# Weight split of item 1 moved from VectorE to GpSimd, and the order of work at the head of each feed-forward block

## The chip, the core and the metric

One core of one Trainium2 chip. The kernel is written instruction by instruction for the five engines: TensorE (PE in the profile, its weight loads as PEld), VectorE (DVE), ScalarE (ACT), GpSimd (POOL), and SyncE (SP), which issues the DMAs. The metric is device time in microseconds of one execution; the time before is the median of three runs. Everything is float32, split in the kernel into a high and a low part for TensorE.

## The reference, cut to what matters

Two networks run one after the other. The first (attention, gated delta rule, experts) takes the first 1190 us and is not touched. The second has two layers, and in each layer two feed-forward blocks of this form, with a token mixer between them:

```
def swiglu_ffn(x, w13, w2):
    a, u = jnp.split(x @ w13, 2, axis=-1)
    return (jax.nn.silu(a) * u) @ w2

for l in range(DEPTH_2):                      # 2 layers
    h = layer_norm(ALPHA * h + 0.5 * swiglu_ffn(h, ffn1_w13[l], ffn1_w2[l]), ...)
    h = layer_norm(ALPHA * h + token_mix(h, ...), ...)
    h = layer_norm(ALPHA * h + 0.5 * swiglu_ffn(h, ffn2_w13[l], ffn2_w2[l]), ...)
```

x is 528 tokens by 1024 features, w13 is 1024 x 5504, w2 is 2752 x 1024. So there are four feed-forward blocks in all; in the last of them 512 tokens are enough.

## The kernel before, in words

**Tiles.** The hidden width 2752 is cut into 22 tiles f = 0 to 21 (`FT`). Tiles come in groups of 6, 8 and 8 (`GROUPS`); after each group the part of `@ w2` that it allows (the "down" products, eight feature tiles m) is run. Tokens are taken in two halves of 264.

**Float32 by parts.** Each weight piece is split: ScalarE writes the rounded part `w_hi` (`split_act`, L2641, signals `w_h`), then a second engine writes the rest, `w_lo = raw - w_hi`. Which engine does so is read from the list `ON_VECTOR` (L2154): VectorE (`split_vector`, L2659) or GpSimd (`split_pool`, L2654). TensorE runs three products, high by high, high by low and low by high.

**Sevens.** Tiles 0, 1, 2 and 21 are computed plainly. Tiles f = 3 to 20 (`F_SEVEN`) are computed with seven half-size products in place of eight, by the scheme of Strassen and Winograd; such a tile is called a seven below. A seven has four weight blocks a11, a12, a21, a22 of 128x512 and seven items x = 0 to 6, each split for one product. Items 0, 1 and 5 are blocks as loaded (a11, a12, a22). Items 4, 3, 2 and 6 are sums, made by VectorE in place in the order of `SUMMED`: `weight_sums` makes item 4 (L2674) and item 3 (L2676), `weight_sum_2` makes item 2 over a11 (L2682) once item 0 has been split, `weight_sum_4` makes item 6 over a12 (L2688) once item 1 has been split. Before the change item 1 and the sums are split on VectorE, items 0 and 5 on GpSimd. While TensorE works on seven f, the other engines prepare the items of seven f+1.

**TensorE's order in a seven** (`seven_pe`, L2811): products i = 0 to 6, 12 matmuls each, 84 in all. i = 2 may start only when ScalarE has copied the result of i = 0 out of its bank (the first `kept`, L2905); i = 4 needs the second `kept` (result after i = 2), i = 5 the third, i = 6 the fourth. ScalarE's order in a seven (`seven`, L2911) mixes these copies with the splits of the next seven's items (`step(x)` splits item x), with the activation of the first token half (L2943), and with the gate of the previous tile (`second_half_gate` L2909, `gate_copy` L2900). VectorE adds (L3033, L3041, L3043), multiplies gate by up (`gated`, L3015) and writes the low part of the gated tile (`gate_low`, L3010).

**Head of a block.** The products of the first seven need sums of token blocks as well: `hidden_sums` (VectorE, L2779 to L2785, four instructions of 128x1056), their high parts (`hidden_sums_high`, ScalarE, L2796) and low parts (`hidden_sums_low`, VectorE, L2807). Before the change all three run at f = 0, ahead of the splits of the pieces 4 and 5 (tile 2's weights) and of the first activation (L2978) on ScalarE, and ahead of the first gating (L3070) on VectorE.

The order on each engine is the order of the code; engines meet only in semaphores. Weights arrive by SyncE's DMAs in two slots of 2 MB; a slot is reloaded when all its pieces are split on both engines (L3590).

Of the kernel before, what the change touches and what calls it, by code (L numbers as in the profile page):

```python
# [12 lines left out]
ACT = mybir.ActivationFunctionType  # L13
# [29 lines left out]
FT = -(-DFF // P)  # L43
# [2061 lines left out]
SUMMED = {4: 1, 3: 2, 2: 3, 6: 4}  # L2105
# [45 lines left out]
S_FFN2 = NS - S_FFN  # L2151
assert eighth % 8 == 0
assert len(CSIZE) == LAYC
ON_VECTOR = [p[4] is not None and p[4][1] in (1, *SUMMED) for p in PIECES]  # L2154

PARS, NPAR = offsets({k: np.zeros((1, n)) for k, n in [
    ("ln_g", 24), ("ln_b", 24), ("pool_scale", 2), ("conv_db", 2), ("conv_g", 2), ("conv_b", 2), ("gn", 4), ("dw", 2 * CW),
# [3 lines left out]
def second_block(E):  # L2161
# [467 lines left out]
    def split_act(act, l, i):  # L2629
        if l == NL - 1 and i >= NS:  # L2630
            return
        c, raw, hi, _ = piece(i)
        landed(act, l, c)
        occupant = next((x for x in range(i - 1, -1, -1) if eighths(x) & eighths(i)), None)
        if occupant is not None and (l is not None or i > 3):
            product_done, n = last_product[occupant]
            product_done.wait(act, l, n)
        f, x = PIECES[i % NS][4] or (0, 0)
        if x in SUMMED:
            ws_sb.wait(act, l, 4 * f + SUMMED[x])  # L2640
        nc.scalar.activation(hi, raw, ACT.Copy).then_inc(w_h.sem, 1)  # L2641

# [107 lines left out]
    def seventh(w, f):  # L2750
        return w * NSEVEN + f - F_SEVEN[0]
# [20 lines left out]
    def g_full(f, f0):  # L2772
        return g_32[:, f - f0, :]
# [114 lines left out]
    def ffn_act(act, l, w):  # L2888
        i = w * S_FFN2
        fin = final(l, w)  # L2890
        downs = [[i + 6 + 7 * sum(x in F_SEVEN for x in range(f0 + nf)) + (f0 + nf == FT) + DK * g + m for m in range(DK)]
                 for g, (f0, nf) in enumerate(GROUPS)]

        def item(f, x):
            split_act(act, l, FIRST_ITEM[seventh(w, f)] + x)

        def gate_copy(f, f0):
            g_sb.wait(act, l, w * FT + f + 1)
            src = g_full(f, f0) if f in F_SEVEN else gs[:, f % 2, :]
            nc.scalar.activation(toks(g_hi[:, f - f0, :], fin), toks(src, fin), ACT.Copy).then_inc(gh_sb.sem, 1)  # L2900

        def kept(f, x, to, b):
            s = seventh(w, f)
            sv_ps.wait(act, l, 7 * s + x)
            nc.scalar.activation(to, PS[:, 4 * (f % 2) + b, 0:width(fin)], ACT.Copy).then_inc(sv_sb.sem, 1)  # L2905

        def second_half_gate(f, f0):
            sv_ps.wait(act, l, 7 * seventh(w, f) + 7)
            nc.scalar.activation(g_full(f, f0)[:, tokens_of(1, fin)], PS[:, 4 * (f % 2), 0:width(fin)], ACT.Silu).then_inc(sl_sb.sem, 1)  # L2909

        def seven(g, f0, nf, f):  # L2911
            alone = f == f0 + nf - 1 or f + 1 not in F_SEVEN
            more = downs[g]
            if not alone:
                after = [[(item, f + 1, x)] for x in range(7)]
            elif f + 1 < FT - 1:
                after = [[], [], [(split_act, act, l, more[0])], [], [(split_act, act, l, more[1])], [], [(split_act, act, l, more[2])]]
            else:
                after = [[], [], [], [], [(split_act, act, l, more[0] - 1)], [], [(split_act, act, l, more[0])]]

            def step(x):
                for call, *args in after[x]:
                    call(*args)

            followed = f > f0
            h0, h1 = tokens_of(0, fin), tokens_of(1, fin)
            if f == F_SEVEN[0]:
                item(f, 6)
            elif followed:
                second_half_gate(f - 1, f0)  # L2930
            step(0)
            if f == F_SEVEN[0]:
                gl_sb.wait(act, l, w * FT + f - 1)
            kept(f, 1, gs[:, 1, 0:width(fin)], 0)
            step(1)
            if followed:
                gate_copy(f - 1, f0)
            if f == F_SEVEN[0]:
                gl_sb.wait(act, l, w * FT + f)
            kept(f, 3, gs[:, 0, h0], 0)  # L2940
            step(2)
            c11_sb.wait(act, l, seventh(w, f) + 1)
            nc.scalar.activation(g_full(f, f0)[:, h0], g_full(f, f0)[:, h0], ACT.Silu)  # L2943
            step(3)
            kept(f, 4, gs[:, 1, LH:LH + width(fin)], 1)
            step(4)
            kept(f, 5, gs[:, 0, h1], 0)
            step(5)
            step(6)
            if alone:  # L2950
                second_half_gate(f, f0)
                split_act(act, l, more[3 if f + 1 < FT - 1 else 1])
                gate_copy(f, f0)

        for g, (f0, nf) in enumerate(GROUPS):
            for f in range(f0, f0 + nf):
                n = w * FT + f
                if f in F_SEVEN:
                    seven(g, f0, nf, f)
                    continue  # L2960
                if f == 0:
                    scale_res(act, l, 2 * w - 1)
                    hidden_sums_high(act, l, w, fin)
                    split_act(act, l, i + 4)
                    split_act(act, l, i + 5)
                    if w == 0:
                        nc.scalar.drain()
                        act.dma_start(par, A["par"][l:l + 1, :, :].rearrange("a p n -> (a p) n")).then_inc(par_in.sem, 16)
                elif f == 1:
                    item(3, 0)  # L2970
                    item(3, 1)
                elif f == FT - 1:
                    split_act(act, l, downs[g][2])
                up_ps.wait(act, l, w * UP + min(2 * f + 1, UP))
                if f >= 2:
                    gl_sb.wait(act, l, n - 1)
                if f < FT - 1:
                    nc.scalar.activation(toks(gs[:, f % 2, :], fin), sums(4 * (f % 2), fin), ACT.Silu).then_inc(sl_sb.sem, 1)  # L2978
                else:
                    nc.scalar.activation(toks(gs[64:128, f % 2, :], fin), sums(4, fin)[0:64], ACT.Silu).then_inc(sl_sb.sem, 1)  # L2980
                if f == 2:
                    item(3, 4)
                    item(3, 5)
                if f != 2:
                    gate_copy(f, f0)
                if f == 1:
                    item(3, 2)
                    item(3, 3)
            for x in range(4 if g < len(GROUPS) - 1 else 3, DK):
                split_act(act, l, downs[g][x])  # L2990
            if g < len(GROUPS) - 1:
                for x in range(7):
                    item(f0 + nf, x)
# [5 lines left out]
    def ffn_dve(dve, l, w):  # L2999
# [17 lines left out]
        def seven(f0, nf, f):  # L3017
# [4 lines left out]
                weight_sums(dve, l, s + 1)  # L3022
            if followed:
                gated(f - 1, f0)
            elif f == F_SEVEN[0]:
                gate_low(f - 1, f0)
                low_item(f, 6)
            if not alone:
                low_item(f + 1, 1)
                weight_sum_2(dve, l, s + 1)  # L3030
            sv_ps.wait(dve, l, 7 * s + 2)
            sv_sb.wait(dve, l, 4 * s + 1)
# [17 lines left out]
        for g, (f0, nf) in enumerate(GROUPS):  # L3050
            for f in range(f0, f0 + nf):
                n = w * FT + f
                if f in F_SEVEN:
                    seven(f0, nf, f)
                    continue
                if f == 0:
                    hidden_sums(dve, l, w, fin)
                    hidden_sums_low(dve, l, w, fin)
                    weight_sums(dve, l, seventh(w, 3))
                elif f == 1:  # L3060
                    low_item(3, 1)
                    weight_sum_2(dve, l, seventh(w, 3))
                    weight_sum_4(dve, l, seventh(w, 3))
                elif f == 2:
                    low_item(3, 2, 3, 4)
                up_ps.wait(dve, l, w * UP + min(2 * f + 2, UP))
                sl_sb.wait(dve, l, n + 1)
                x = gs[:, f % 2, :]
                if f < FT - 1:
                    nc.vector.tensor_tensor(toks(x, fin), toks(x, fin), sums(4 * (f % 2) + 2, fin), ALU.mult).then_inc(g_sb.sem, 1)  # L3070
                else:
                    nc.vector.tensor_tensor(toks(x[0:64], fin), toks(x[64:128], fin), sums(4, fin)[64:128], ALU.mult)
                    nc.vector.drain()
                    nc.vector.tensor_tensor(toks(x[64:128], fin), toks(x[64:128], fin), sums(4, fin)[64:128], ALU.mult).then_inc(g_sb.sem, 1)
                if f != 2:
                    gate_low(f, f0)

            def evacuate(m, h=None, apart=4):
                if g == 0:
# [9 lines left out]
            if g < len(GROUPS) - 1:  # L3089
# [2 lines left out]
                    evacuate(m)  # L3092
                weight_sums(dve, l, seventh(w, f))
                evacuate(5)
                low_item(f, 1)
                weight_sum_2(dve, l, seventh(w, f))
                weight_sum_4(dve, l, seventh(w, f))
                low_item(f, 2, 3)
# [706 lines left out]
```

## Time and profile before

| | |
|---|---|
| median of 3 runs | 3148.46 us (3147.40 to 3149.73) |
| the profiled execution, its own time | 3148.46 us |
| its span, first to last instruction | 3146.7 us |
| TensorE busy | 3042.6 us, 97% |
| VectorE / ScalarE / GpSimd busy | 1706.9 / 1140.1 / 979.3 us |
| mean granted TensorE clock | 0.991 |
| starts of the four feed-forward blocks (`hidden_sums`) | 1193.3, 1797.6, 2172.1, 2776.7 us |

Times in rows are microseconds from the start of the span. A busy share over the whole span says little here, since VectorE is nearly full in the sevens and nearly idle in the down products.

### The profile page before, as it was taken

How to read it: one execution, taken by the hardware profiler on the slowest of the kernel's cores; microseconds unless marked ns; L12 is line 12 of the kernel's file. 1: busy time of each engine (PE TensorE's matmuls, PEld its weight loads, DVE VectorE, ACT ScalarE, POOL GpSimd, SP SyncE). 2: the span in 40 equal slices, each digit the busy share in tenths (PEclk: the TensorE clock that was granted, in tenths of full speed). 3: DMA queues.
4: the chain of work that ended last, by engine and by line, in shares of the span. 5: the costliest groups of instructions: out<-in, count | busy, mean ns of one | idle time of the engine just before them, and what ended most of it. 6: DMA issues, size and time to landing. Idle time of an engine off the chain costs nothing. (4 is left out here: it accounts for less than half of the span.)

```text
span 3146.7 us, 57288 instructions
## 1 busy us (share of the span) xinstructions
PE 3042.6 (97%) x23846; PEld 2483.9 (79%) x23846; DVE 1706.9 (54%) x2678; ACT 1140.1 (36%) x2208; POOL 979.3 (31%) x699
## 2 busy tenths in 40 slices
PE   7999999989999989999999999999999999999998
PEld 4465578644444439999999999999999999888896
DVE  3153855641122147758474569466686556377583
ACT  2041422110000026435524545346453443364453
POOL 1020256300000014232564432344332356343322
PEclk9999999999999999999999999999999999999998
DMA  7540100239999972222231122321322222112221
GB/s 317 190 160 30 54 3 3 97 143 428 428 428 428 429 295 87 95 108 79 91 108 54 55 95 81 108 101 60 109 106 89 95 81 81 55 68 108 108 74 54
DMA packets 37772, 439.03 MB, mean 140 GB/s; under 512 B 5910, under 2 KB 6678, under 8 KB 11542
## 3 DMA queue, kind: packets, MB, share of 16 engines
q1 hardware_dynamic: 36088, 434.24, 35.3%
q8 instruction: 178, 2.92, 0.4%
q10 hardware_dynamic: 1444, 1.36, 0.1%
q14 instruction: 62, 0.51, 0.0%
HBM read 432.70 MB, written 2.10 MB: 138 GB/s over the span
## 5 line engine op out<-in xcount | busy, mean ns | idle before, releaser
L2654 POOL TENSOR_TENSOR w_lo<-low,w_hi 128x512 fp32r<-128x512 f32 (+4 forms) x310 | 632.7, 2045 | 1549.0 <-ACT w_hi L2641 1544.1
L2641 ACT ACTIVATE w_hi<-low 128x512 fp32r<-128x512 f32 (+3 forms) x670 | 492.7, 744 | 525.2 <-PE PS L2704 288.1
L2836 PE MATMUL PS<-t_hi,w_hi 128*128 128x264 f32 (+1 forms) x1152 | 333.3, 289 | 12.6 <-ACT low L2905 9.6
L2836 PE MATMUL PS<-t_hi,w_lo 128*128 128x264 f32 (+1 forms) x1152 | 327.6, 284 | 0.0
L2836 PE MATMUL PS<-t_lo,w_hi 128*128 128x264 f32 (+1 forms) x1152 | 326.6, 283 | 0.0
L2659 DVE TENSOR_TENSOR w_lo<-low,w_hi 128x512 fp32r<-128x512 f32 x360 | 242.8, 692 | 7.3 <-ACT w_hi L2641 6.8
L2836 PE MATMUL PS<-h_hi,w_lo 128*128 128x264 f32 (+1 forms) x864 | 245.3, 284 | 0.0
L2836 PE MATMUL PS<-h_lo,w_hi 128*128 128x264 f32 (+1 forms) x864 | 244.8, 283 | 0.0
L2836 PE MATMUL PS<-h_hi,w_hi 128*128 128x264 f32 (+1 forms) x864 | 244.6, 283 | 0.0
L2704 PE MATMUL PS<-g_hi,w_hi 128*128 128x264 f32 x1056 | 231.9, 287 | 5.9 <-DVE g_lo L3010 5.9
L2836 PEld LDWEIGHTS PS<-t_hi,w_hi 128*128 128x128 f32 x1152 | 217.4, 189 | 24.8 <-ACT low L2905 24.3
L2704 PE MATMUL PS<-g_lo,w_hi 128*128 128x264 f32 x1056 | 229.2, 284 | 0.0
L1909 PE MATMUL PS<-arena 128*64 128x512 f32 x1024 | 223.1, 593 | 0.2 <-DMA arena<-wts_dram 0.2
L2704 PE MATMUL PS<-g_hi,w_lo 128*128 128x264 f32 x1008 | 218.8, 285 | 0.0
L2836 PEld LDWEIGHTS PS<-t_lo,w_hi 128*128 128x128 f32 x1152 | 217.7, 189 | 0.0
L2836 PEld LDWEIGHTS PS<-t_hi,w_lo 128*128 128x128 f32 x1152 | 216.9, 188 | 0.0
L3086 DVE SCALAR_TENSOR_TENSOR high<-PS,high 128x528 f32<-128x528 f32 (+1 forms) x84 | 59.1, 704 | 286.9 <-PE PS L2704 204.2
L2704 PE MATMUL PS<-h_hi,w_hi 128*128 128x264 f32 x928 | 203.3, 289 | 4.7 <-ACT low L2978 4.5
L2704 PE MATMUL PS<-h_lo,w_hi 128*128 128x264 f32 x928 | 200.0, 286 | 0.0
L2704 PE MATMUL PS<-h_hi,w_lo 128*128 128x264 f32 x928 | 200.0, 286 | 0.0
L1909 PEld LDWEIGHTS PS<-arena 128*64 128x64 f32 x1024 | 79.0, 137 | 141.2 <-issue 139.7
L2704 PEld LDWEIGHTS PS<-g_hi,w_hi 128*128 128x128 f32 x1056 | 170.5, 189 | 9.4 <-DVE g_lo L3010 7.1
(435 smaller groups left out, 6565.7 us busy)
## 6 DMA issues: line engine op xcount, KB each, us to landing
arena<-wts_dram SPq DMA_DIRECT2D x108, 2048.0 KB, 18.1
low<-wts_dram SPq DMA_DIRECT2D x70, 2048.0 KB, 7.8
arena<-wmod_dram SPq DMA_DIRECT2D x9, 2048.0 KB, 7.9
low<-wts_dram SPq DMA_DIRECT2D x12, 1536.0 KB, 6.4
arena<-na_bias_dram SPq DMA_DIRECT2D x16, 512.0 KB, 3.6
arena<-x_dram SPq DMA_DIRECT2D x2, 2048.0 KB, 8.2
high<-tab_dram SPq DMA_DIRECT2D x1, 2225.0 KB, 25.4
low<-wts_dram SPq DMA_DIRECT2D x2, 1024.0 KB, 5.4
```

The lines of the kernel that those rows point to most:

```text
L1909: last = nc.tensor.matmul(PS[a:b, 2 + 2 * j + half, :], xe[:, k, j * CAP:(j + 1) * CAP], w[:, x, k % 4, :], start=(k == 0), stop=(k == DK ...
L2641: nc.scalar.activation(hi, raw, ACT.Copy).then_inc(w_h.sem, 1)
L2654: nc.gpsimd.tensor_tensor(lo, raw, hi.bitcast(F32), ALU.subtract).then_inc(w_lp.sem, 1)
L2659: nc.vector.tensor_tensor(lo, raw, hi.bitcast(F32), ALU.subtract).then_inc(w_lv.sem, 1)
L2704: mm = nc.tensor.matmul(bank(b, h), w[wi], halves(x[xi])[:, h, :], **ends)
L2836: last = nc.tensor.matmul(PS[:, b, 0:n], wt[wi][:, k, :], xs[xi], start=(i in (0, 1, 3) and k == 0 and j == 0), stop=(k == 3 and j == 2), ...
L3086: nc.vector.scalar_tensor_tensor(toks(res[:, m, :], fin), sums(2 * (m % apart), fin), 0.5, toks(res[:, m, :], fin), ALU.mult, ALU.add).the ...
```

## The change

Three edits. First, item 1 leaves `ON_VECTOR`: 72 splits (18 sevens in 4 blocks) go from VectorE to GpSimd, and the calls `low_item(..., 1)` go away. Second, in a seven ScalarE now splits item 2 of the next seven and activates the first half ahead of the second `kept`. Third, the head of a block is reordered: `hidden_sums` and its high parts come after the gating of tile 0, `hidden_sums_low` and `weight_sum_2` and `weight_sum_4` of seven 3 come at tile 2, and tile 2's own gate copy, gate low part and item 6 stand at tile 2.

```
-ON_VECTOR = [p[4] is not None and p[4][1] in (1, *SUMMED) for p in PIECES]
+ON_VECTOR = [p[4] is not None and p[4][1] in SUMMED for p in PIECES]
...
-            followed = f > f0
+            followed = f > f0 and f - 1 in F_SEVEN
             h0, h1 = tokens_of(0, fin), tokens_of(1, fin)
-            if f == F_SEVEN[0]:
-                item(f, 6)
-            elif followed:
+            if followed:
                 second_half_gate(f - 1, f0)
             step(0)
-            if f == F_SEVEN[0]:
-                gl_sb.wait(act, l, w * FT + f - 1)
             kept(f, 1, gs[:, 1, 0:width(fin)], 0)
             step(1)
             if followed:
                 gate_copy(f - 1, f0)
+            step(2)
+            c11_sb.wait(act, l, seventh(w, f) + 1)
+            nc.scalar.activation(g_full(f, f0)[:, h0], g_full(f, f0)[:, h0], ACT.Silu)
             if f == F_SEVEN[0]:
                 gl_sb.wait(act, l, w * FT + f)
             kept(f, 3, gs[:, 0, h0], 0)
-            step(2)
-            c11_sb.wait(act, l, seventh(w, f) + 1)
-            nc.scalar.activation(g_full(f, f0)[:, h0], g_full(f, f0)[:, h0], ACT.Silu)
             step(3)
...  ScalarE, tiles 0 to 2
                 if f == 0:
                     scale_res(act, l, 2 * w - 1)
-                    hidden_sums_high(act, l, w, fin)
                     split_act(act, l, i + 4)
                     split_act(act, l, i + 5)
...
-                if f != 2:
-                    gate_copy(f, f0)
-                if f == 1:
+                gate_copy(f, f0)
+                if f == 0:
+                    hidden_sums_high(act, l, w, fin)
+                elif f == 1:
                     item(3, 2)
                     item(3, 3)
+                elif f == 2:
+                    item(3, 6)
...  VectorE, a seven
             if followed:
                 gated(f - 1, f0)
-            elif f == F_SEVEN[0]:
-                gate_low(f - 1, f0)
-                low_item(f, 6)
             if not alone:
-                low_item(f + 1, 1)
                 weight_sum_2(dve, l, s + 1)
...  VectorE, tiles 0 to 2
-                if f == 0:
-                    hidden_sums(dve, l, w, fin)
+                if f == 2:
                     hidden_sums_low(dve, l, w, fin)
-                    weight_sums(dve, l, seventh(w, 3))
-                elif f == 1:
-                    low_item(3, 1)
                     weight_sum_2(dve, l, seventh(w, 3))
                     weight_sum_4(dve, l, seventh(w, 3))
-                elif f == 2:
                     low_item(3, 2, 3, 4)
...
-                if f != 2:
-                    gate_low(f, f0)
+                gate_low(f, f0)
+                if f == 0:
+                    hidden_sums(dve, l, w, fin)
+                    weight_sums(dve, l, seventh(w, 3))
+                elif f == 2:
+                    low_item(3, 6)
```

The same `low_item(f, 1)` is also dropped between two groups.

## Rows read from the trace of the kernel before

**Rows 1.** Who waited for whom, all blocks: us in total, times, longest us.
```profile
PEld PS L2836 <- ACT low L2905: 24.3, 57, 1.9
...
PE PS L2704 <- ACT low L2978: 4.5, 2, 2.5
PE PS L2701 <- ACT low L2978: 2.6, 1, 2.6
```
**Rows 2.** Timeline of VectorE in a seven: start us, us, line, out<-in.
```profile
1339.33 0.42 DVE L3043 TENSOR_TENSOR low<-PS,low 128x264 f32<-128x264 f32 x1
...
1340.43 0.69 DVE L2674 TENSOR_TENSOR low<-low 128x512 f32<-128x512 f32 x1
1341.22 1.61 DVE L2676 TENSOR_TENSOR low<-low 128x512 f32<-128x512 f32 x1
1342.92 0.71 DVE L3015 TENSOR_TENSOR high<-high,low 128x528 f32<-128x528 f32 x1
...
1344.33 0.69 DVE L2682 TENSOR_TENSOR low<-low 128x512 f32<-128x512 f32 x1
...
1348.48 1.53 DVE L3041 TENSOR_TENSOR low<-low 128x264 f32<-128x264 f32 x1
1349.94 0.42 DVE L3043 TENSOR_TENSOR low<-PS,low 128x264 f32<-128x264 f32 x1
```
**Rows 3.** Timeline of GpSimd in the same seven.
```profile
1340.54 1.74 POOL L2654 TENSOR_TENSOR w_lo<-low,w_hi 128x512 fp32r<-128x512 f32 x1 [1.43 <-ACT w_hi L2641]
```
**Rows 4.** Timeline of ScalarE in the same seven, in brackets the idle time before.
```profile
1344.21 0.38 ACT L2905 ACTIVATE low<-PS 128x264 f32<-128x264 f32 x1
1345.13 0.63 ACT L2641 ACTIVATE w_hi<-low 128x512 fp32r<-128x512 f32 x1 [0.54 <-DVE low L2682]
1345.67 0.41 ACT L2943 ACTIVATE high<-high 128x264 f32<-128x264 f32 x1
...
1346.51 0.37 ACT L2905 ACTIVATE low<-PS 128x264 f32<-128x264 f32 x1
```
**Rows 5.** Timeline of TensorE, first matmul of product i = 5, one seven earlier.
```profile
1336.31 0.39 PE L2836 MATMUL PS<-t_hi,w_hi 128*128 128x264 f32 x1 [0.15 <-ACT low L2905]
```
**Rows 6.** Timelines of GpSimd and VectorE, two GpSimd pieces back to back.
```profile
1822.63 3.00 POOL L2654 TENSOR_TENSOR w_lo<-low,w_hi 128x512 fp32r<-128x512 f32 x2 [6.07 <-ACT w_hi L2641]
```
```profile
1824.57 1.60 DVE L2676 TENSOR_TENSOR low<-low 128x512 f32<-128x512 f32 x1
```
**Rows 7.** Timelines of ScalarE and VectorE, first seven of the second group.
```profile
1288.24 0.39 ACT L2905 ACTIVATE low<-PS 128x264 f32<-128x264 f32 x1 [0.28 <-PE PS L2836]
```
```profile
1291.37 0.69 DVE L2682 TENSOR_TENSOR low<-low 128x512 f32<-128x512 f32 x1
```
**Rows 8.** Timeline of ScalarE, head of the second block.
```profile
1801.59 4.08 ACT L2796 ACTIVATE t_hi<-low 128x1056 fp32r<-128x1056 f32 x5
1805.58 1.99 ACT L2641 ACTIVATE w_hi<-low 128x1024 fp32r<-128x1024 f32 x2
...
1808.89 0.61 ACT L2978 ACTIVATE low<-PS 128x528 f32<-128x528 f32 x1
```
**Rows 9.** Timeline of VectorE, head of the second block.
```profile
1797.57 1.26 DVE L2779 TENSOR_TENSOR low<-low 128x1056 f32<-128x1056 f32 x1 [2.95 <-POOL h_lo L2590]
...
1802.80 6.98 DVE L2807 TENSOR_TENSOR t_lo<-low,t_hi 128x1056 fp32r<-128x1056 f32 x5
```
**Rows 10.** Timeline of TensorE, head of the second block to its first seven.
```profile
1809.64 0.36 PE L2704 MATMUL PS<-h_hi,w_hi 128*128 128x264 f32 x1 [2.03 <-ACT low L2978]
...
1821.44 0.29 PE L2836 MATMUL PS<-h_hi,w_hi 128*128 128x264 f32 x1
...
1824.35 0.29 PE L2836 MATMUL PS<-t_hi,w_hi 128*128 128x264 f32 x1
...
1830.69 0.39 PE L2836 MATMUL PS<-t_hi,w_hi 128*128 128x264 f32 x1 [1.70 <-ACT low L2905]
```
**Rows 11.** Busy time by stretch, third block's head: us, PE busy (matmuls), granted clock.
```profile
2185.00:2187.00 2.00, 2.00 (x11) 0.50 0.00 0
```

More of the change, by code:

```diff
@@ L2637, in split_act @@
             product_done.wait(act, l, n)
-        f, x = PIECES[i % NS][4] or (0, 0)
-        if x in SUMMED:
+        if ON_VECTOR[i % NS]:
+            f, x = PIECES[i][4]
             ws_sb.wait(act, l, 4 * f + SUMMED[x])
@@ L3094, in ffn_dve @@
                 evacuate(5)
-                low_item(f, 1)
                 weight_sum_2(dve, l, seventh(w, f))
```

## The prediction

> **What bounds the kernel now.** I read the page first (TensorE busy 97% of the span), then the waits of TensorE, then the timelines of all engines over one seven and over the head of a block. In the waits the reader is to see that little is left to gain in this part: weight loads of the sevens waited 24.3 us for ScalarE's copies (the `kept` of L2905), and the matmuls 4.5 + 2.6 = 7.1 us for the first activation of a block, in three of the four blocks [rows 1]. Nothing else in the four blocks that the change touches exceeds a few us.
>
> In a seven TensorE's own pace follows from the 24 matmuls between 1821.44 and 1824.35, 2.91 us or 0.121 us each [rows 10]: 84 of them are 10.2 us. The real period is longer, from 1339.33 to 1349.94, 10.6 us, and over it VectorE runs one instruction behind the other [rows 2]. So VectorE sets the period in the sevens and TensorE loses 0.4 us in each, at product i = 5 [rows 5]. The path is: `weight_sum_2` (L2682) ends at 1345.02, ScalarE, which had waited for it, splits item 2 (1345.13), activates (1345.67), splits item 3, copies at 1346.51 to 1346.88, and i = 5 starts [rows 4].
>
> The second thing to see is VectorE's two long rows. L2676 and L2674 are the same operation on the same shape, yet take 1.61 and 0.69 us; L3041 takes 1.53 where L3043, as wide, takes 0.42 [rows 2]. GpSimd's piece was issued at 1340.54 and recorded for 1.74 us, to 1342.28; L2676 ended at 1342.83, 0.55 later [rows 2, 3]. So an instruction of VectorE with both inputs in SBUF and one of GpSimd do not run together. Two pieces back to back took 3.00 us, and the L2676 issued at 1824.57 ended at 1826.17, again 0.54 after GpSimd at 1825.63 [rows 6]: VectorE gets one turn between two pieces and is then held again. A piece alone holds VectorE some 1.3 us (1.74 less the 0.45 it waited for L2674 to finish reading). The two pieces per seven cost VectorE 0.92 + 1.11 = 2.0 us of its 10.6.
>
> The Trainium skill says the same in its page SBUF — State Buffer, section Who interferes with whom: a VectorE instruction with two SBUF inputs contends with a GpSimd instruction that reads SBUF, and the later one blocks fully. The trace agrees (1.61 against 0.69 us); by that rule the sum is the one below, without it the change would be the faster rival further down.
>
> **Edit 1, item 1 to GpSimd.** VectorE sheds one split, 0.61 us of pitch, in each seven; GpSimd takes up a piece of 1.3 us right behind item 0. I walk one period, with W the end of L2682 as zero. ScalarE: split of item 2 from 0.11, activation 0.65, the second `kept` (edit 2) 0.97 to 1.35. TensorE starts i = 4 at S = 1.40. Then i = 4 ends 1.46 later, plus 0.2 for the signal: the fourth `kept` runs 3.07 to 3.46. Item 6's split needs i = 5 done, 4.58 to 5.21; item 0's needs the gate of the second half after i = 6, 6.28 to 6.91; `kept` of i = 0 at 7.46, item 1's split 7.75 to 8.38. VectorE: everything to L3041 fits as before (3.5), L3043 must wait for i = 5 (4.55), item 6's low part 5.30 to 5.97, L2674 6.06 to 6.75, L2676 6.85 to 7.54. GpSimd's item 0, ready at 6.99, gets its turn at 7.42 and holds until 8.71; L3015, issued at 7.63, ends at 9.28. Item 1 is ready at 8.46, so it takes the next turn, 9.15 to 10.44, and holds L2682 of the next seven, which ends at 10.99. The period goes from 10.6 to 11.0. It is the shed 0.6 against a hold of 1.0 on the instruction that releases ScalarE. `weight_sum_4`, which now waits for GpSimd's item 1, finds it done at 10.44: no cost. Bounds: 10.6 if the new hold falls where VectorE waits anyway, 11.3 if the full 1.3 is added to 10.6 less 0.6.
>
> Each block has 1 + 6 + 5 = 12 such steps from seven to seven, the first seven's own being counted next; 48 in all. 48 x 0.38 = **18 us** (0 to 33).
>
> **Edit 2, the second copy behind item 2.** The copy that frees TensorE's i = 4 ran at 1344.21, before L2682 had ended; now it waits for it [rows 4]. i = 4 stands one product (1.46 us) earlier in TensorE's order than i = 5, which bound before. In the first seven of a group no lag has built up. In the second group, `kept` of i = 0 at 1288.24 puts TensorE's start at 1286.57 and i = 4 at 1292.4; L2682 ended at 1292.06 [rows 7], with the hold of edit 1 (item 0's and 1's pieces around L2674 and L2676) 1292.39, so i = 4 starts at 1293.8, 1.4 late, where i = 5 was 0.1 late before. 1.3 us twice in a block, 8 x 1.3 = **10 us** (without the hold 1.0 each, 8 us). Inside a group this lag is kept, not paid again.
>
> **Edit 3, the head of a block.** I walk the second block; ScalarE is free of its residual scaling at 1801.6 in both versions [rows 8]. After: pieces 4 and 5 to 1803.6, table load and activation of tile 0 end at 1805.5 (before 1809.50). TensorE's wait of 2.0 us at 1809.64 [rows 10] is gone: it starts tile 2 at 1807.4 and its first seven at 1819.1, where it started at 1821.44. But `hidden_sums`, which ran hidden from 1797.57 [rows 9], now waits for the gating of tile 0 and for GpSimd's pieces 4 and 5 (1024 columns each, 2.4 us by twice the piece of 512, from 1802.7 to 1807.6): 4 x 1.35 us (1.26 and the drain), 1808.1 to 1813.4. Its high parts follow each sum, to 1814.5; items 0 and 1 to 1815.6; activation of tile 1 to 1816.1; VectorE gates, ScalarE copies to 1817.5, `gate_low` to 1818.3. Now comes `hidden_sums_low`, 4.8 us when nothing holds it (6.98 with GpSimd beside it [rows 9]), to 1823.0, and only then `weight_sum_2`, 1823.8. Behind its signal ScalarE stands with item 2: split 2 and 3, activation of tile 2, items 4 and 5, to 1826.5; VectorE's low parts 2 to 4 and the gating 1827.3; gate copy 1828.0, item 6, item 0 of the next seven 1829.1, and then the first `kept` at 1829.4. TensorE has finished i = 0 and i = 1 at 1822.0 and stands 7.4 us, where i = 2 started at 1824.35. Next late is `weight_sum_2` of seven 4: item 6's low part 1829.4, two sums with GpSimd's items 0 and 1 between them, 1833.65; i = 4 at 1835.05, i = 5 at 1836.5. Before, i = 5 started at 1830.69 [rows 10]. Net 5.8 us later, the 2.0 saved included. The other blocks by the same walk from their own scaling ends: 5.8, 5.6, 5.8. Sum **23 us**. Bounds: 10 if the sums of seven 4 are ready by then, so that only the lateness of i = 2 counts beside the 1.8 us that i = 5 waited before (4 x about 2.6), and 30 with the clock below.
>
> The clock: behind a stop of 2.5 us in the third block the granted clock was 0.50, 1.2 GHz, at 2185 to 2187 [rows 11]: at least 1 us of work lost in those 2 us. After a stop of 7.4 us I expect the same and take 3 us at half clock, an estimate, so i = 2 and i = 3 end 1.5 us later; that lies inside the wait for i = 4 (2.65). Uncovered it is 4 x 1.5 = 6 us.
>
> At nothing: item 1 between groups (VectorE and GpSimd idle there for several us in each down product); SyncE's slots, freed a few us later at most, are needed three sevens on.
>
> **Sum.** 18 + 10 + 23 = 51 us on the profiled execution's own 3148.46 us (span 3146.7 and 1.8 around it), which is also the median: about 3200 us, 1.6% slower.
>
> **Rivals.**
> - The hold is hidden, the period stays at 10.6: only the orders cost, 8 + 23 = 31, 3180 us. For it: VectorE gains 0.5 to 1 us of waiting per seven in my walk. Against: the hold lands on L2682 itself. It shows as L3015 or L3043 waiting while L2682 stays at 0.69.
> - The head costs nothing, as the hidden sums find room: 18 + 10, less the 7 us of rows 1, about 3170 us. Against: ScalarE's order puts item 2 ahead of the first `kept`.
> - Faster: relief of VectorE decides. With its 10.6 less 0.6 below TensorE's 10.2, the 48 steps give back 0.4 each, 19 us, and the head its 7: 3122 us. It needs GpSimd's pieces to fall wholly into VectorE's waits and the head to be free; from a period above 10.6 on it is lost. The change does do what it says in one respect, the 2 us stops of L2978 go.
> - Worse: period 11.3 and the clock uncovered, 33 + 10 + 30, about 3222 us.
>
> **Numbers.** A difference of 0.2% (6 us) is about what a measurement of this kernel can tell from none. Chances: forecast (3188 to 3212) 0.56, hidden hold 0.14, free head 0.08, worse 0.12, faster 0.07, and 0.03 for a mixture that ends within 0.2%. So slower 0.90, the same 0.03, faster 0.07. The range runs from the free head to past the worst, 3170 to 3225.
>
> **What would show it.** Period of L3043 in the middle of a group 11.0 us; L2682 recorded at about 1.6 us in place of 0.69; the wait of TensorE at i = 4, with i = 5 unheld; waits of L2836 for L2905 up from 24 to some 85 us (per block 7.4 and about 1.5 at the head, 12 x 0.8, 2 x 1.4); none for L2978; a stop of 7 us in each first seven. I am wrong if the period is at or under 10.6, or if the first `kept` of seven 3 comes within 3 us of the end of i = 0.

## The result, and the profile after

| | before | after |
|---|---|---|
| median | 3148.15 us (4 runs, 3147.40 to 3149.73) | 3198.09 us (4 runs, 3197.02 to 3201.87) |
| span of the profiled execution | 3146.7 us | 3196.7 us |
| VectorE / GpSimd busy | 1706.9 / 979.3 us | 1660.3 / 1088.8 us |
| mean granted TensorE clock | 0.991 | 0.987 |

The change costs 49.9 us: a ratio of 1.0161, 95% interval 1.0143 to 1.0178. Lines from 2925 on have moved a little: the gating of a seven is L3013 (was L3015), the last addition L3037 (was L3043), the activation of the first half L2936, the gating of tiles 0 to 2 L3059.

Waits of TensorE in the changed kernel, us in total, times, longest, weight loads first:
```profile
PEld PS L2836 <- ACT low L2905: 81.6, 64, 8.4
...
```
```profile
PE PS L2836 <- ACT low L2905: 38.7, 58, 1.3
PE PS L2836 <- DVE w_lo L2659: 29.5, 4, 8.2
```
They answer to [rows 1]. The 24.3 us have become 81.6, nearly one wait in each of the 72 sevens, and four long stops have come up. Their matmul is put down to a low part on VectorE; that low part was there first, and the longest wait of the weight load beside it, 8.4 us, names ScalarE's copy, which came last. Nothing waits for the first activation of a block any more.

VectorE in a seven of the second group, changed kernel (start, us, line, out<-in):
```profile
1347.24 0.43 DVE L3037 TENSOR_TENSOR low<-PS,low 128x264 f32<-128x264 f32 x1 [0.62 <-PE PS L2836]
...
1349.52 0.69 DVE L2676 TENSOR_TENSOR low<-low 128x512 f32<-128x512 f32 x1
1350.30 1.62 DVE L3013 TENSOR_TENSOR high<-high,low 128x528 f32<-128x528 f32 x1
1352.02 1.62 DVE L2682 TENSOR_TENSOR low<-low 128x512 f32<-128x512 f32 x1
...
1358.26 0.43 DVE L3037 TENSOR_TENSOR low<-PS,low 128x264 f32<-128x264 f32 x1 [0.62 <-PE PS L2836]
```
GpSimd in the same seven, items 0 and 1 back to back:
```profile
1349.69 3.39 POOL L2654 TENSOR_TENSOR w_lo<-low,w_hi 128x512 fp32r<-128x512 f32 x2 [1.66 <-ACT w_hi L2641]
```
ScalarE, in the same seven:
```profile
1353.75 0.63 ACT L2641 ACTIVATE w_hi<-low 128x512 fp32r<-128x512 f32 x1 [1.14 <-DVE low L2682]
1354.28 0.41 ACT L2936 ACTIVATE high<-high 128x264 f32<-128x264 f32 x1
1354.60 0.37 ACT L2905 ACTIVATE low<-PS 128x264 f32<-128x264 f32 x1
```
The period is 11.02 us, 1347.24 to 1358.26 (10.6 in [rows 2]). Two instructions in succession are held to 1.62 us: L3013 while GpSimd does item 0, L2682 while it does item 1. ScalarE stands 1.14 us for that sum, then splits item 2 and activates, and only then makes the copy that frees TensorE. VectorE now has free time: at 60 of the 72 additions L3037 it waits for TensorE, 0.62 us in the rows above. It is no longer full, and the kernel is slower.

TensorE in the same group: i = 4 of its first seven and of the next ones, with the idle time before.
```profile
1299.98 0.39 PE L2836 MATMUL PS<-t_hi,w_hi 128*128 128x264 f32 x1 [1.18 <-ACT low L2905]
1310.97 0.39 PE L2836 MATMUL PS<-t_hi,w_hi 128*128 128x264 f32 x1 [0.54 <-ACT low L2905]
1321.99 0.39 PE L2836 MATMUL PS<-t_hi,w_hi 128*128 128x264 f32 x1 [0.53 <-ACT low L2905]
```
The head of the second block, ScalarE:
```profile
1836.64 1.15 ACT L2641 ACTIVATE w_hi<-low 128x512 fp32r<-128x512 f32 x2 [6.39 <-DVE low L2682]
...
1841.77 0.37 ACT L2905 ACTIVATE low<-PS 128x264 f32<-128x264 f32 x1
```
VectorE there:
```profile
1820.72 1.25 DVE L2779 TENSOR_TENSOR low<-low 128x1056 f32<-128x1056 f32 x1
...
1830.92 4.83 DVE L2807 TENSOR_TENSOR t_lo<-low,t_hi 128x1056 fp32r<-128x1056 f32 x5
1835.84 0.69 DVE L2682 TENSOR_TENSOR low<-low 128x512 f32<-128x512 f32 x1
...
1839.45 0.70 DVE L3059 TENSOR_TENSOR low<-low,PS 128x528 f32<-128x528 f32 x1
```
TensorE there, i = 2 and i = 4 of seven 3:
```profile
1842.19 0.59 PE L2836 MATMUL PS<-t_hi,w_hi 128*128 128x264 f32 x1 [7.16 <-DVE w_lo L2659]
...
1847.71 0.39 PE L2836 MATMUL PS<-t_hi,w_hi 128*128 128x264 f32 x1 [0.72 <-ACT low L2905]
```
And stretches of 2 us there (us, TensorE busy, matmuls, granted clock, DMA share, GB/s):
```profile
1840.00:1842.00 2.00, 0.00 (x0) 0.50 0.00 0
1842.00:1844.00 2.00, 1.81 (x8) 0.50 0.44 86
1844.00:1846.00 2.00, 2.00 (x12) 0.54 0.92 356
1846.00:1848.00 2.00, 1.28 (x11) 1.00 0.81 344
```
The order is that of the walk in the prediction: the hidden sums stand behind the gate, their low parts (4.83 us) behind tile 1, and the first copy of seven 3 comes at 1841.77. TensorE stops for 7.16 us, and the granted clock is at 0.50 (1.2 GHz) when it resumes, until just before 1846. The products i = 2 and i = 3 took 1847.71 less 0.72 less 1842.19, 4.80 us, against 2.91 at full clock.

### The profile page after: what moved, and what is told of

Same layout as the page of the kernel before. It is cut to its first block, busy times and chain, and to the rows that moved or that the text cites. A ratio compares the mean times of both kernels' runs of the same rounds, so it can differ in the third digit from the quotient of the medians.

```text
span 3196.7 us, 57284 instructions
## 1 busy us (share of the span) xinstructions
PE 3044.7 (95%) x23846; PEld 2485.2 (78%) x23846; DVE 1660.3 (52%) x2606; ACT 1149.1 (36%) x2208; POOL 1088.8 (34%) x771
## 4 chain that ended last, share of the span: by engine, by line
PE 43%; DVE 12%; ACT 5%; issue 2%; DVEq 1%; ACTq 0%
PE PS L2704 20%; PE PS L2836 11%; PE PS L2701 4%; DVE high L3013 3%; DVE low L2682 3%; PE PS L2715 2%; ACT w_hi L2641 2%; PE PS L3216 2%; DVE low L2674 1%; DVE low L2676 1%; PE PS L2300 1%; DVE w_lo L2659 1%; DVE g_lo L3008 1%; PE PS L3251 1%; ACT low L2905 1%
## 5 line engine op out<-in xcount | busy, mean ns | idle before, releaser
L2654 POOL TENSOR_TENSOR w_lo<-low,w_hi 128x512 fp32r<-128x512 f32 (+4 forms) x382 | 742.1, 1953 | 1489.7 <-ACT w_hi L2641 1484.8
L2836 PE MATMUL PS<-t_hi,w_hi 128*128 128x264 f32 (+1 forms) x1152 | 337.6, 293 | 68.2 <-ACT low L2905 38.7
L2836 PE MATMUL PS<-t_hi,w_lo 128*128 128x264 f32 (+1 forms) x1152 | 330.9, 287 | 0.0
L2836 PE MATMUL PS<-t_lo,w_hi 128*128 128x264 f32 (+1 forms) x1152 | 330.2, 287 | 0.0
L2836 PEld LDWEIGHTS PS<-t_hi,w_hi 128*128 128x128 f32 x1152 | 221.4, 192 | 81.6 <-ACT low L2905 81.6
L2836 PE MATMUL PS<-h_hi,w_lo 128*128 128x264 f32 (+1 forms) x864 | 244.9, 283 | 0.0
L2836 PE MATMUL PS<-h_lo,w_hi 128*128 128x264 f32 (+1 forms) x864 | 244.4, 283 | 0.0
L2836 PE MATMUL PS<-h_hi,w_hi 128*128 128x264 f32 (+1 forms) x864 | 244.4, 283 | 0.0
L2836 PEld LDWEIGHTS PS<-t_lo,w_hi 128*128 128x128 f32 x1152 | 221.6, 192 | 0.0
L2836 PEld LDWEIGHTS PS<-t_hi,w_lo 128*128 128x128 f32 x1152 | 220.8, 192 | 0.0
L2659 DVE TENSOR_TENSOR w_lo<-low,w_hi 128x512 fp32r<-128x512 f32 x288 | 191.9, 687 | 23.2 <-ACT w_hi L2641 23.1
```

Of the source, the lines that this page charges most:

```text
L2654: nc.gpsimd.tensor_tensor(lo, raw, hi.bitcast(F32), ALU.subtract).then_inc(w_lp.sem, 1)
L2659: nc.vector.tensor_tensor(lo, raw, hi.bitcast(F32), ALU.subtract).then_inc(w_lv.sem, 1)
L2836: last = nc.tensor.matmul(PS[:, b, 0:n], wt[wi][:, k, :], xs[xi], start=(i in (0, 1, 3) and k == 0 and j == 0), stop=(k == 3 and j == 2), ...
```

## Experiments

Each ratio is to the kernel before, run on the same chip beside it, with a 95% interval. An interval is about 5 us to either side, so the difference of two such runs is known only to about 7 us. Where a smaller one matters below, it is read from the traces.

### The three edits, each alone

The first is the kernel before with item 1 out of `ON_VECTOR` and no other edit.

> The kernel before with edit 1 alone: item 1 split on GpSimd, ScalarE's order and the head of a block as before. My theory (GpSimd's piece holds VectorE): by the walk of the prediction with the second copy in its old place, VectorE is still the bound, sheds 0.6 and is held 1.0 more per seven, so the period of L3043's successor in the middle of a group goes from 10.6 to 11.0 us, TensorE still waits at product i = 5, and the kernel is 18 to 22 us slower, about 3168 us. Rival (the piece falls into VectorE's waits): period 10.6 or less, 3148 us within 3. Rival (relief): period 10.2, about 3130 us.

Measured: 3167.19 us, ratio 1.0066 (1.0049 to 1.0083), +20.2. VectorE:
```profile
1342.53 0.42 DVE L3042 TENSOR_TENSOR low<-PS,low 128x264 f32<-128x264 f32 x1
...
1344.42 1.61 DVE L2676 TENSOR_TENSOR low<-low 128x512 f32<-128x512 f32 x1
1346.12 1.62 DVE L3015 TENSOR_TENSOR high<-high,low 128x528 f32<-128x528 f32 x1
1347.83 0.69 DVE L2682 TENSOR_TENSOR low<-low 128x512 f32<-128x512 f32 x1
...
1353.44 0.42 DVE L3042 TENSOR_TENSOR low<-PS,low 128x264 f32<-128x264 f32 x1
```
The period is 10.91, where 11.0 was expected, and VectorE has no gap: three instructions are held in each seven (L3040 too) instead of two. Here the new hold lands on the gating, not on L2682. The price in the period is about 0.3 us with the old order of copies (10.61 to 10.92 in most steps) and with the new one (10.71 in the next run, 11.02 with both edits). That makes 15 us over the 48 steps. Some 3 us more lie between the groups: from the last addition of one group to the first of the next it takes 0.3 us longer each time (47.15 against 46.84 and 60.34 against 60.01 in the first block). The rest of the 20 is at the heads of the blocks.

The second is the kernel before with the second copy behind item 2 and the activation:
```
-            kept(f, 3, gs[:, 0, h0], 0)
             step(2)
             c11_sb.wait(act, l, seventh(w, f) + 1)
             nc.scalar.activation(g_full(f, f0)[:, h0], g_full(f, f0)[:, h0], ACT.Silu)
+            kept(f, 3, gs[:, 0, h0], 0)
```

> The kernel before with edit 2 alone: ScalarE splits item 2 and activates the first half ahead of the second copy. My theory: TensorE's wait moves from i = 5 to i = 4 and it loses 1.0 us more once in the first seven of each chain, 8 to 12 times in all, while the period stays at VectorE's 10.6: 8 to 11 us slower, about 3157 us. Rival (the copy sets the period): 1 us more in each of 60 sevens, 3200 us or more. Rival (order is free): 3148 us.

Measured: 3163.70 us, ratio 1.0057 (1.0041 to 1.0074), +16.7: twice the lower end of what was expected. TensorE:
```profile
1291.54 0.39 PE L2836 MATMUL PS<-t_hi,w_hi 128*128 128x264 f32 x1 [0.87 <-ACT low L2905]
1302.26 0.39 PE L2836 MATMUL PS<-t_hi,w_hi 128*128 128x264 f32 x1 [0.21 <-ACT low L2905]
1312.97 0.39 PE L2836 MATMUL PS<-t_hi,w_hi 128*128 128x264 f32 x1 [0.21 <-ACT low L2905]
```
The loss at the start of a group is there (0.87 us), but so are two that I had left out: the period is 10.7, not 10.6, in three of the four blocks, and VectorE now waits for TensorE and ScalarE in it (36 steps x 0.1 = 4 us), and at the heads of the four blocks i = 4 waits 1.38, 2.73, 2.28 and 1.64 us, where in the kernel before i = 5 waited 0.45, 1.70, 0.45 and 0.77. With 8 x 0.87 = 7 us at the starts of groups and 5 us more at the heads these make 16 of the 16.7.

The third is the new head alone, with item 1 on VectorE and the old order in a seven:

> The kernel before with edit 3 alone: the head of each block as changed, item 1 still on VectorE, the old order of copies. My theory: the 2 us stops for the first activation go, stops of about 7 to 8 us in each first seven come (split between products i = 1 and i = 2, since item 1's low part now also stands behind the low parts of the hidden sums): 20 to 24 us slower, about 3170 us. Rival (hidden sums find room): 3141 us.

Measured: 3169.82 us, ratio 1.0077 (1.0060 to 1.0093), +22.8, with the period at 10.6. TensorE stops in each first seven as expected, at i = 1 for 2.12 to 3.77 us and at i = 2 for 3.39 to 4.66. Alone the three come to 59.7 us, together to 49.9. The next two runs look for the 10 us between.

### The changed kernel with one edit taken back

Without edit 3 (edits 1 and 2 remain, the head as before):

> The changed kernel without edit 3 (item 1 on GpSimd and the second copy behind item 2, the head of a block as before). By the prediction's sum the head is worth 23 us of the 51: 3175 to 3178 us. By the runs of the edits alone (20, 17 and 23 us, sum 60 against 51 together) the overlap of 9 us lies somewhere: if it lies between edits 1 and 2 (both lengthen the same period), this run is at 3147 + 28 = 3175 us with a period of 11.0; if edits 1 and 2 add in full (37 us, 3184 us), the overlap lies at the head, where edit 3's late first copy covers the late i = 4 of edit 2.

Measured: 3185.05 us, ratio 1.0129 (1.0112 to 1.0146), +37.7, and not the 3175 to 3178 us of the prediction's sum. So edits 1 and 2 add in full (20.2 + 16.7 = 36.9) and the overlap lies at the head. TensorE, i = 4 of the first seven of the block and of the second group:
```profile
1225.35 0.59 PE L2836 MATMUL PS<-t_hi,w_hi 128*128 128x264 f32 x1 [2.84 <-ACT low L2905]
```
```profile
1295.60 0.39 PE L2836 MATMUL PS<-t_hi,w_hi 128*128 128x264 f32 x1 [1.18 <-ACT low L2905]
```
With the old head the late copy of edit 2 stops TensorE at each first seven for 2.84, 2.14, 1.87 and 3.59 us, 10.4 in all. In the changed kernel the stop of 7 us at i = 2 comes just ahead and leaves 0.72 us in the second block, 0.49 in the fourth and nothing in the others. The 9 us between are about the 10 looked for. Edit 3 on top of the others is worth 12 us, not 23.

Without edit 2 (the old order of the second copy, edits 1 and 3 remain):

> The changed kernel with the second copy ahead of item 2 again, as it was before (edits 1 and 3 remain). If edit 2 costs in the changed kernel what the prediction gave it (10 us): 3188 us. If it costs what it did alone (17 us): 3181 us. If edit 1's longer hold covers it in the period (10.9 us with edit 1 alone against 11.0 with all), it is worth 48 x 0.1 and the first sevens' part only: 3190 to 3194 us, period 10.9.

Measured: 3186.85 us, ratio 1.0127 (1.0112 to 1.0143), +39.5, so 10.4 us less than the whole change. It is what the prediction gave to edit 2 (10 us), though by its interval the time alone does not rule out the 17 us that edit 2 costs alone. The traces say where the difference lies: alone edit 2 adds 5 us of waits at the heads, in the changed kernel the waits at i = 4 there are 1.2. The period without it is 10.9.

### What makes the stop at the head

Two runs move parts of edit 3. The first swaps two steps of VectorE at tile 2:
```
                 if f == 2:
-                    hidden_sums_low(dve, l, w, fin)
                     weight_sum_2(dve, l, seventh(w, 3))
                     weight_sum_4(dve, l, seventh(w, 3))
+                    hidden_sums_low(dve, l, w, fin)
                     low_item(3, 2, 3, 4)
```

> The changed kernel with one swap on VectorE at tile 2: the weight sums of items 2 and 6 of seven 3 stand ahead of the low parts of the hidden sums instead of behind them. So the sum that ScalarE's split of item 2 waits for ends 4.8 us earlier. Theory A (the first copy of seven 3 is late because ScalarE stands behind that sum, as the prediction put it): the stop of TensorE, 7.2 us in the second block, shrinks by most of 4.8 us, and four blocks give back 10 to 19 us: 3179 to 3188 us. Theory B (it is late because VectorE has the low parts of the hidden sums, three low parts of items and only then the gating of tile 2, for which ScalarE's gate copy ahead of the first copy waits): only ScalarE's share of 0.3 us between them goes, the stop stays at 6.8 to 7.2 us and the time at 3195 to 3198 us. From the profile of the changed kernel B is the likelier: VectorE works without a gap from the low parts to the gating but for 0.24 us.

Measured: 3202.14 us, ratio 1.0175 (1.0158 to 1.0192). That is 4 us over the changed kernel and above both ranges, but the intervals overlap. VectorE, ScalarE, and TensorE's i = 2:
```profile
1833.64 5.89 DVE L2807 TENSOR_TENSOR t_lo<-low,t_hi 128x1056 fp32r<-128x1056 f32 x5
...
1841.26 0.69 DVE L3059 TENSOR_TENSOR low<-low,PS 128x528 f32<-128x528 f32 x1
```
```profile
1834.60 1.14 ACT L2641 ACTIVATE w_hi<-low 128x512 fp32r<-128x512 f32 x2
1841.99 0.64 ACT L2900 ACTIVATE g_hi<-low 128x528 fp32r<-128x528 f32 x1 [6.24 <-DVE low L3059]
```
```profile
1844.00 0.59 PE L2836 MATMUL PS<-t_hi,w_hi 128*128 128x264 f32 x1 [7.78 <-DVE w_lo L2659]
```
ScalarE got item 2's sum early and was through with its splits at 1835.7, and then stood 6.24 us for the gating of tile 2: theory B for the wait. TensorE's stop did not shrink; it is 7.78 us against 7.16, and some 0.6 us longer in each of the four blocks. Whatever order VectorE takes, its work ahead of that gating is the same, but GpSimd's piece of item 5 now fell into the hidden sums' low parts (5.89 us against 4.83).

The second puts the four hidden sums and the first weight sums back to the start of tile 0, with the low parts still at tile 2:

> The changed kernel with the four hidden sums and the weight sums of seven 3 back at the start of tile 0 on VectorE, where they run beside ScalarE's residual scaling; the low parts stay at tile 2 and ScalarE's order is not touched. Theory (the sums' 5.4 us are moved into the open by edit 3, and this is a part of the 7.2 us stop that is separate from the low parts): the high parts run right behind the gate copy of tile 0, 1819.7 to 1823.8 on the clock of the changed kernel instead of to 1827.2, the activation of tile 1 comes some 3.2 us earlier, and with it all that follows: stop 4 us, 4 x 3.2 = 13 us back, 3185 us. Rival (the low parts alone, behind tile 1's gate, make the stop; the sums were in free time): 3195 to 3200 us.

Measured: 3194.29 us, ratio 1.0147 (1.0130 to 1.0164): 4 us under the changed kernel, which the intervals don't separate, and not 13. VectorE, then TensorE's i = 2, in the second block:
```profile
1815.78 2.72 DVE L2674 TENSOR_TENSOR low<-low 128x512 f32<-128x512 f32 x1
1818.60 2.71 DVE L2676 TENSOR_TENSOR low<-low 128x512 f32<-128x512 f32 x1
```
```profile
1841.54 0.59 PE L2836 MATMUL PS<-t_hi,w_hi 128*128 128x264 f32 x1 [6.44 <-DVE w_lo L2659]
```
With the hidden sums early, the weight sums meet GpSimd's pieces of 1024 columns and take 2.72 us each instead of 0.69, and the gating of tile 0 behind them comes 2.9 us later (1821.23; 1818.36 in the changed kernel). What the move gave was lost to that hold in three of the four blocks, whose stops are 6.44, 6.79 and 7.56 us. The first block shows the move without it. There the pieces came after the weight sums:
```profile
1199.14 0.69 DVE L2674 TENSOR_TENSOR low<-low 128x512 f32<-128x512 f32 x1
```
```profile
1225.45 0.59 PE L2836 MATMUL PS<-t_hi,w_hi 128*128 128x264 f32 x1 [3.26 <-ACT low L2905]
```
The stop is 3.26 us instead of 6.45. i = 2 starts at 1225.45, against 1225.39 in the changed kernel, although ScalarE's scaling began 2.75 us later (1192.74 against 1189.99). So the open sums cost about 3 us in a block, as the theory had it, and the theory missed the hold that moving them brings. About half of the stop is left then, with the low parts behind tile 1. No run moved them alone in the changed kernel; the next run, which has them behind tile 0 on the kernel before, waits 0.70 us there.

The good half of edit 3, the early first activation, was tried on the kernel before: ScalarE activates tile 0 before the hidden sums' high parts, VectorE gates it before their low parts, and all else stays.

> The kernel before with one thing reordered at the head of each block: on ScalarE the first activation (the one TensorE waits for) stands ahead of the high parts of the hidden sums, and on VectorE the low parts of the hidden sums stand behind the gating of tile 0 (the sums themselves stay where they were). My theory (an early activation is worth what TensorE waited for it, if nothing else is made late): TensorE's waits on the first activation, 4.5 + 2.6 us, go, and with them the half clock behind the stops, 1 us or so each: 7 to 12 us faster, 3135 to 3140 us. Rival (the head is as full as the changed kernel showed, and any delay of the low parts stops the first seven): the activation's waits go, but new waits of the sevens' matmuls for low parts appear at the first seven and take it all back, 3146 to 3155 us.

Measured: 3144.48 us, ratio 0.9994 (0.9985 to 1.0003): no difference that can be told. The stops at the first activation are gone, but TensorE:
```profile
1821.03 0.39 PE L2836 MATMUL PS<-t_hi,w_hi 128*128 128x264 f32 x1 [0.70 <-ACT low L2905]
```
```profile
1827.79 0.39 PE L2836 MATMUL PS<-t_hi,w_hi 128*128 128x264 f32 x1 [1.68 <-ACT low L2905]
```
A new wait of 0.70 us at i = 2 has come up, and i = 5 waits 1.68 as it did before ([rows 10], 1.70). That start is 2.90 us earlier than before's, but this block began 1.95 us earlier (L2779 at 1795.62 against 1797.57); of the 2.03 us stop taken away, 0.95 is left. Over the four blocks the matmuls' waits of L2836 for L2905 rose from 9.6 to 14.4 us, which takes back 4.8 of the 7.1.

### The opposite of edit 1

If holding VectorE is what a piece on GpSimd costs, fewer pieces there should help. First item 5 too goes to VectorE:
```
-ON_VECTOR = [p[4] is not None and p[4][1] in (1, *SUMMED) for p in PIECES]
+ON_VECTOR = [p[4] is not None and p[4][1] in (1, 5, *SUMMED) for p in PIECES]
```

> The kernel before with the opposite of edit 1: item 5 too is split on VectorE, so that GpSimd keeps one piece per seven. If a GpSimd piece holds VectorE for longer than VectorE needs for the piece itself, VectorE takes 0.6 us more work and loses 1.1 us of holding: its period falls from 10.6 to about 10.1, under TensorE's 10.2, the waits of L2836 for L2905 nearly vanish and the kernel is 15 to 20 us faster, about 3130 us. Rival (VectorE's load alone counts): period 11.2, some 29 us slower, about 3177 us.

Measured: 3136.05 us, ratio 0.9959 (0.9945 to 0.9973), -11. VectorE:
```profile
1339.70 0.69 DVE L2674 TENSOR_TENSOR low<-low 128x512 f32<-128x512 f32 x1
1340.48 1.73 DVE L2676 TENSOR_TENSOR low<-low 128x512 f32<-128x512 f32 x1
...
1349.92 0.69 DVE L2674 TENSOR_TENSOR low<-low 128x512 f32<-128x512 f32 x1
```
The period is 10.22, TensorE's own, so no more is to be had inside a group. The gain is under the 15 to 20 expected, though the interval (8.5 to 17 us) reaches into that. Inside the groups the loss is gone: the weight loads of L2836 waited 24.3 us for L2905 in the kernel before, some 19 of it in the 48 steps, which were 10.6 us long. Now they wait 11.8 us, 12 times, and all 12 are in the first sevens of the groups, where it was 5 us before. i = 5 of the first seven of the second group, which did not wait before:
```profile
1295.19 0.39 PE L2836 MATMUL PS<-t_hi,w_hi 128*128 128x264 f32 x1 [0.49 <-ACT low L2905]
```
VectorE has item 5's low part to write ahead of the sums there. So 19 us were won in the steps and some 6 given back at the starts, and that is what the expectation left out.

With the early activation as well:

> The kernel before with item 5 also split on VectorE (GpSimd keeps item 0 alone in the sevens) and with the earlier first activation of the run beside this one. If the two gains are independent: 11 us from item 5 and 7 to 12 from the head, 3124 to 3130 us. Rival: VectorE, which now makes item 5's low part in the head too, has no room there, and the sum is no more than the 11 us of item 5 alone, 3134 to 3138 us. The period of a seven is 10.2 us by both.

Measured: 3131.89 us, ratio 0.9954 (0.9941 to 0.9968). It lies between what the two theories gave, and its interval is nearly that of item 5 alone, so no gain from the early activation is shown here.

Then all seven items on VectorE, which leaves GpSimd with nothing in the sevens:

> The kernel before with all seven items of each seven split on VectorE, so that GpSimd has no piece at all in the sevens. Theory of taking turns (a piece on GpSimd holds VectorE for about 1.0 us beyond its own work, the split costs VectorE 0.61 to 0.78): VectorE gets 0.3 to 0.4 us freer still than with items 1 and 5, TensorE's own 10.2 us stay the period, no row of the sevens' sums is longer than 0.7 us, and the time is 3130 to 3137 us, like the 3136 us with item 5 alone moved, or a few us better where the first sevens of a group waited for held sums. Rival (VectorE has no room for a seventh split, GpSimd's help is needed): period 10.4 to 10.8, 3145 to 3165 us.

Measured: 3130.87 us, ratio 0.9948 (0.9931 to 0.9964). The page's busy times, and VectorE:
```profile
PE 3027.5 (97%) x23846; PEld 2478.3 (79%) x23846; DVE 1663.9 (53%) x2822; ACT 1148.3 (37%) x2208; POOL 764.3 (24%) x555
```
```profile
1338.74 0.69 DVE L2676 TENSOR_TENSOR low<-low 128x512 f32<-128x512 f32 x1
...
1346.46 0.43 DVE L3043 TENSOR_TENSOR low<-PS,low 128x264 f32<-128x264 f32 x1 [0.36 <-PE PS L2836]
```
VectorE has 144 instructions more than in the kernel before (2822 against 2678) and is busy 43 us less (1663.9 against 1706.9); it even waits for TensorE, 0.36 us in this seven. No sum in the group is held. The interval overlaps that of item 5 alone (0.9945 to 0.9973), so a further gain over it isn't shown.

Last, that with the early activation:

> The kernel before with all seven items of each seven on VectorE, and the first activation of each block early as in the run that tried it alone. If what each alone gave adds (17 us from the items, 3 to 4 us from the activation): 3127 us, and no wait of TensorE on the first activation. Rival: VectorE, which has two more low parts of items to write at tiles 1 and 2, is late there with the gating, the wait only moves on to the first seven, and the time is that of the items alone, 3131 us or a few us more.

Measured: 3127.22 us, ratio 0.9940 (0.9926 to 0.9954), the best of all, 19 us under the kernel before. Its interval overlaps that of the run without the early activation, so the 3 us between them aren't shown, and most of the 19 are the items'. The waits on the first activation are gone, but those for ScalarE's copies have grown, from 7.4 us (9 times) with all items alone:
```profile
PE PS L2836 <- ACT low L2905: 11.4, 12, 2.3
```

## Why the prediction was right, and where it was not

- **Edit 1.** The period was put at 11.0 and is 11.02 (10.88 in the last block, where it was 10.55), with L2682 held to 1.62 us. That makes 36 x 0.41 + 12 x 0.33 = 19 us against 18. The walk had edit 2 in it, though: edit 1's own share of the period is 0.3 us, 15 us, and edit 2's 0.1. Alone edit 1 cost 20.2, some 3 of it between the groups, which the prediction put at nothing. The mechanism, an extra turn of GpSimd that costs VectorE more than the split it sheds, is shown from both sides: one more piece a seven on GpSimd +20, one fewer -11, two fewer -17 us, each with an interval that leaves out no change.
- **Edit 2.** Its term held in the sum: 1.18 us at the start of a group against 1.3, and 10.4 us when taken back against 10. Part of that agreement is luck: the prediction had the whole price at the starts of groups and said that inside a group the lag is not paid again, yet the period is 0.1 us longer with the edit. That it costs 17 alone was missed in the expectation; the price depends on what stops TensorE just ahead.
- **Edit 3.** The stop at i = 2 was put at 7.4 us; it is 6.45, 7.16, 7.62 and 8.24 in the four blocks. In the second block i = 5 starts at 1849.29; taking off the 12.75 us by which its scaling ends later (1814.34 against 1801.59) gives 1836.54, where the walk had 1836.5. Net 5.9, and 5.7 in each of the three others by the same reading: 23 us. This is the lateness with all three edits in, and the walk was made so; it is not the price of edit 3, which is 12 us when taken back. Of the reasons given, "behind its signal ScalarE stands with item 2" did not decide: the swap at tile 2 took that wait away and the stop stayed. What decides is VectorE's work ahead of the gating of tile 2: the open sums, some 3 us, and the low parts, 4.83 us, whose share is read from the trace and was not tried alone.
- **The clock.** Half clock was expected after the stop, with 1.5 us lost inside the wait for i = 4. In the second block the loss was 4.80 - 2.91 = 1.9 us, and the wait shrank from the 2.65 of the walk to 0.72; in the first and third nothing of it is left. Yet i = 4 starts 5.50 to 5.52 us after i = 2 in all four, when ScalarE's copy releases it. The cover was there, as said, but was nearly used up.
- **The sum.** 19 + 8 x 1.1 + 23 = 51 us by the trace after, 51 forecast, 49.9 measured. As prices of edits its parts were off: edits 1 and 2 together cost 37.7 us, not 28, and edit 3 on top of them 12, not 23, since at the heads edit 2's late copy and edit 3's late first copy stop the same engine. The waits of L2836 were put at 85 us and are 81.6.
- **The rivals.** "Hidden hold" is out by the period; "free head" by the stops of 6.45 to 8.24 us and the 12 us of the run without edit 3; "faster" by its own condition, though its idea was right the other way round: relief of VectorE does pay, and here it comes from taking pieces away from GpSimd.

## What to carry to other kernels

Before moving work from a full engine to an idle one, look in the trace for rows of the same operation with two durations, and price the hold beside what is shed; here moving a split of 0.6 us away brought a hold of 0.9 us, on an engine that was full. When a step is moved behind a point that releases another engine, follow everything that stands ahead of that point in its new queue, not only the step that is awaited. Prices of edits measured alone don't add where two of them stop the same engine at the same place.

## What the runs showed of the hardware

In the rows shown, every held VectorE instruction has both inputs in SBUF. In the changed kernel the gating of tile 1, which reads one input from PSUM, ran at its usual 0.70 us inside GpSimd's two pieces:
```profile
1828.87 0.70 DVE L3059 TENSOR_TENSOR low<-low,PS 128x528 f32<-128x528 f32 x1 [1.29 <-ACT low L2973]
```
```profile
1827.83 2.54 POOL L2654 TENSOR_TENSOR w_lo<-low,w_hi 128x512 fp32r<-128x512 f32 x2 [7.60 <-ACT w_hi L2641]
```
The Trainium skill says so too, in SBUF — State Buffer, section Who interferes with whom: a VectorE instruction with at most one SBUF input, outside the modes that use two ports for one input, does not contend with GpSimd. The trace agrees (0.70 us here; 1.62 for L3013, which has two).

The two engines take turns. With two pieces queued on GpSimd, VectorE got one instruction in between (L2676 in [rows 6]) or, as in the changed kernel, had one instruction held by each piece. A hold by a 512-column piece adds 0.9 to 1.0 us to a 0.7 us instruction, one by a 1024-column piece 2.0 us (2.72 against 0.69). Nor does the busy time show a hold: I had not expected that VectorE would be less busy with two more splits in each seven than with GpSimd's help.
